# Four edits to a recurrent and attention kernel: block-wise first loads, an earlier split, a later wait, a rearranged final norm

## Chip, cores and metric

One core of one Trainium2 chip. The metric is the time of one execution in microseconds (us) on the device. TensorE does the matmuls, VectorE and ScalarE work on rows of 128 partitions, GpSimd prepares constants, and SyncE (SP) issues nearly all transfers between memory and the on-chip buffers.

## What is computed

A sequence of 256 tokens of width 1024, float32, goes through two layers and a last norm:

```python
def rms_norm(x, g):
    return x * lax.rsqrt(jnp.mean(x * x, axis=-1, keepdims=True) + NORM_EPS) * g

h = rms_norm(x, rg_norm)                       # layer 0: gated linear recurrence
proj = h @ w_in; xb, gate = halves(proj)       # 1024 -> 2 x 1024
xb = causal_depthwise_conv(xb, conv_w, conv_b) # width 4
y = rg_lru(xb, ...)                            # two block-diagonal gates, then a scan over tokens
x = x + (y * silu(gate)) @ w_out
h = rms_norm(x, at_norm)                       # layer 1: attention of 8 heads
q, k, v, gate = split(h @ w_in2)               # 1024 -> 4 x 1024
o = causal_softmax_attention(rotary(q), rotary(k), v)   # one block of 256 keys: plain causal
x = x + (o * silu(gate)) @ w_out2
out = rms_norm(x, final_norm)
```

## The kernel before

The activations stay on the chip for the whole run, with channels on partitions: `xt` holds x transposed, 8 tiles of 128 channels by 256 tokens side by side. The weights stream in as 32 chunks of 1 MB (128 partitions by 2048 words): X0 to X3 and G0 to G3 are the columns of the first projection (branch and gate, 256 columns each), O0 to O3 the rows of the first output projection, then Q, K, V, S (the gate) and P in rounds of two heads. `CHUNKS` (line 33) gives their order, which is the order of loading.

A chunk lands in one of four `raw` buffers. For a float32 result from a faster matmul format it is split in two: ScalarE rounds it to the high half (`split_hi`, line 520, work on line 529), VectorE subtracts to get the low half (`split_lo`, line 766, work on line 770). TensorE then runs three matmuls for each tile: high by high, high by low, low by high (`split3`, line 274). Before a chunk, `piece_ready` (line 279) makes TensorE wait for both halves. X0 alone is multiplied without a split, straight from `raw` (`first_project`, line 284), as two passes of plain float32. The trace gives all matmuls to line 272.

The order on each engine is written out by hand, and semaphores tie the engines together. The places that the change touches:

- The first loads (lines 192 to 196, on SP): four pieces of x and four of X0 in turn, then X1 in four pieces. x lies in memory as an array of 128 rows of 8 KB, and each 1 MB chunk too; a piece is 2 KB of each row. SP then loads on, each chunk as soon as its `raw` buffer is free.
- The convolutions of the first two rounds. ScalarE starts them with the last tap (`conv_start`, line 560, two instructions a round); VectorE adds the other three taps (`conv`, line 811, six instructions a round, line 820). Then come X2's halves on both engines. TensorE's order is G0, `gates(0)` (lines 349 to 359, 16 matmuls that wait for the first convolution), X2, `gates(1)`, X3, and so on.
- The end of layer 0 (lines 398 to 412): O0 and O1 one after the other, then O2 and O3 together, column by column, so that the result of a pair of columns is done early. VectorE adds these pairs to x (line 921). Ahead of the loop TensorE waits for both halves of O2, for both of O3 and for the last activations (`y_ready`).
- The final norm (lines 747 to 760 and 1009 to 1022). Token tiles t = 0, 1 have two halves of 512 channels each, in four accumulators. ScalarE squares and sums each (line 751) and takes the root (line 755). VectorE multiplies each by the gains (line 1016), takes the reciprocal of the root (line 1019) and scales the second half (line 1022), ScalarE scales the first half (line 760). SP writes the four quarters out (lines 216 to 222), for each t the second half first.

Of the kernel before, what the change touches and what calls it, by code (L numbers as in the profile page):

```python
# [9 lines left out]
T = 256  # L10
P = 128
KT = D // P
WARM = 12
NPIECE = 4
TT = T // P
# [12 lines left out]
CHUNK = KT * CW  # L28
# [9 lines left out]
PIECES = {0: 4, 1: 4, 2: 2}  # L38
# [10 lines left out]
def slot(n):  # L49
    return (n - 1) % NSPLIT  # L50
# [14 lines left out]
    return 16 * sum(pieces(m) == 1 for m in range(n % NRAW, n + 1, NRAW))  # L65


def build(nc, x_t, w, w_r, consts, tables, g_last, out_t):
    ctx = ExitStack()
    with ctx:  # L70
        def sb(name, cols, dt=F32):
# [8 lines left out]
        raw = [sb(f"raw{j}", CHUNK) for j in range(NRAW)]  # L80
        whi = [sb(f"whi{j}", CHUNK, F32R) for j in range(NSPLIT)]
        wlo = [sb(f"wlo{j}", CHUNK, F32R) for j in range(NSPLIT)]
        xt = sb("xt", KT * T)
# [81 lines left out]
        def piece(n, c):  # L165
            words = CHUNK // pieces(n)
            return slice(c * words, (c + 1) * words)
# [3 lines left out]
        @block.sync  # L171
        def _(sp):
            def load(n):

                if n == NRAW:
                    sp.wait_ge(x0_done, 1)
                elif n > NRAW:
                    sp.wait_ge(lo_rdy[slot(n - NRAW)], parts(n - NRAW))
                j = n % NRAW
                if n in PIECES:  # L180
                    for c in range(pieces(n)):
                        sp.dma_start(raw[j][:, piece(n, c)], w[n, :, piece(n, c)]).then_inc(piece_in[n][c], 16)
                else:
                    sp.dma_start(raw[j][:, :], w[n]).then_inc(raw_in[j], 16)

            def load_gates(r):

                if r > 1:
                    sp.wait_ge(r_done, r - 1)
                sp.dma_start(rr[:, r % 2 * GCHUNK:(r % 2 + 1) * GCHUNK], w_r[r]).then_inc(r_in[r % 2], 16)  # L190

            for c in range(NPIECE):
                at = slice(c * KT * T // NPIECE, (c + 1) * KT * T // NPIECE)
                sp.dma_start(xt[:, at], x_t[:, at]).then_inc(x_in[c], 16)
                sp.dma_start(raw[0][:, piece(0, c)], w[0, :, piece(0, c)]).then_inc(piece_in[0][c], 16)
            load(1)
            sp.dma_start(tab[:, 0:P], tables[:, 0:P]).then_inc(i_in, 16)
            load(2)
            load_gates(0)
            load(3)  # L200
            load_gates(1)
            for n in range(4, N["G2"] + 1):
                load(n)
            load_gates(2)
            load(N["G3"])
            sp.dma_start(tab[:, P:], tables[:, P:]).then_inc(t_in, 16)
            load(N["O0"])
            load_gates(3)
            for n in range(N["O1"], N["Q1"]):
                load(n)  # L210
            sp.wait_ge(ss_done, 2)
            sp.dma_start(g_bc[:, 0:D], g_last.to_broadcast([P, D])).then_inc(g_in, 16)
            for n in range(N["Q1"], len(CHUNKS)):
                load(n)

            for t in range(TT):
                for n in (1, 0):
                    sp.wait_ge(out_v if n else out_a, t + 1)
                    i = 2 * t + n
                    sp.dma_start(out_t[t * P:(t + 1) * P, n * 2 * T:(n + 1) * 2 * T],  # L220
                                 xt[:, i * 2 * T:(i + 1) * 2 * T]).then_inc(out_w, 16)
            sp.wait_ge(out_w, 4 * 16)
# [47 lines left out]
        def _(pe):  # L270
# [8 lines left out]
            def piece_ready(n, c):  # L279
                have = parts(n) - pieces(n) + c + 1  # L280
                pe.wait_ge(hi_rdy[slot(n)], have)
                pe.wait_ge(lo_rdy[slot(n)], have)
# [50 lines left out]
            def out_column(n, r, c, start=False, stop=False):  # L333
                hi, lo = whi[slot(n)], wlo[slot(n)]
                for k in range(HT):
                    o = slice(k * D + c * P, k * D + c * P + P)
                    y = slice(r * RW + k * T, r * RW + (k + 1) * T)
                    last = split3(A[c // 2][:, (c % 2) * T:(c % 2 + 1) * T], hi[:, o], lo[:, o], yhi[:, y], ylo[:, y],
                                  start and c % 2 == 0 and k == 0, stop and k == HT - 1)
                return last  # L340
# [58 lines left out]
            out_rg(1)  # L399
            n2, n3 = N["O2"], N["O3"]  # L400
            piece_ready(n2, 0)
            piece_ready(n3, 0)
            y_ready(4)
            for c in range(KT):
                l2 = out_column(n2, 2, c)
                if c == KT - 1:
                    l2.then_inc(used[slot(n2)], 1)
                l3 = out_column(n3, 3, c, stop=True)
                if c == KT - 1:
                    l3.then_inc(used[slot(n3)], 1)  # L410
                elif c % 2:
                    l3.then_inc(out_done, 1)
# [106 lines left out]
        def _(act):  # L519
            def split_hi(name, c=0):  # L520
                n = N[name]
                j = n % NRAW
                if n in PIECES:
                    act.wait_ge(piece_in[n][c], 16)
                else:
                    act.wait_ge(raw_in[j], landed(n))
                if n >= NSPLIT:
                    act.wait_ge(used[slot(n)], turns(n) - 1)
                nc.scalar.activation(whi[slot(n)][:, piece(n, c)], raw[j][:, piece(n, c)], ACT.Copy)\  # L529
                    .then_inc(hi_rdy[slot(n)], 1)  # L530
# [29 lines left out]
            def conv_start(r):  # L560
                act.wait_ge(xn_rdy, r + 1)
                if r > 1:

                    act.wait_ge(r_done, r - 1)
                    act.wait_ge(ix_rdy, r - 1)
                for m in range(HT):
                    s = slice(r % 2 * RW + m * T, r % 2 * RW + (m + 1) * T)
                    c = (r * HT + m) * NCONST + TAPS
                    nc.scalar.activation(xc[:, s], xn[:, s], ACT.Identity, bias=con[:, c:c + 1],
                                         scale=con[:, c - 1:c]).then_inc(xc_init, 1)  # L570
# [63 lines left out]
            rms(1, W[3])  # L634
            keep_rms(1, W[3])
            conv_start(0)
            conv_start(1)
            split_hi("X2")
            split_hi("X3")
            load_table(ACT.Exp)  # L640
            act.wait_ge(hb_rdy, 1)
# [105 lines left out]
            for i in range(4):  # L747
                t, half = i // 2, i % 2
                act.wait_ge(fin_done, i + 1)
                dump = (tg[:, :], qT[:, :], rnd(gs, 0), rnd(gs, 1))[i]  # L750
                nc.scalar.activation(dump, A[i][:, :], ACT.Square, accum_out=ssq[:, i:i + 1]).then_inc(ssq_rdy, 1)
                if half:
                    act.wait_ge(ssq_rdy, i + 1)
                    act.wait_ge(bias2_rdy, t + 1)
                    nc.scalar.activation(rms2[:, t:t + 1], ssq[:, i:i + 1], ACT.Sqrt, bias=bias2[:, t:t + 1],
                                         scale=1.0 / D).then_inc(rms2_rdy, 1)
                    act.wait_ge(rinv2_rdy, t + 1)
                    act.wait_ge(xg_rdy, i)
                    o = xt[:, (i - 1) * 2 * T:i * 2 * T]
                    nc.scalar.activation(o, o, ACT.Copy, scale=rinv2[:, t:t + 1]).then_inc(out_a, 1)  # L760

        @block.vector
        def _(dve):
            tt, stt, ts = nc.vector.tensor_tensor, nc.vector.scalar_tensor_tensor, nc.vector.tensor_scalar

            def split_lo(name, c=0):
                n = N[name]
                s = slot(n)
                dve.wait_ge(hi_rdy[s], parts(n) - pieces(n) + c + 1)
                tt(wlo[s][:, piece(n, c)], raw[n % NRAW][:, piece(n, c)], f(whi[s])[:, piece(n, c)], ALU.subtract)\  # L770
                    .then_inc(lo_rdy[s], 1)
# [106 lines left out]
            branch(0, W[0])  # L878
            branch(1, W[1])
            conv(0)  # L880
            conv(1)
            split_lo("X2")
            gate(0, "G0", W[2])
            split_lo("X3")
            input_gate(0)
# [124 lines left out]
            for i in range(4):  # L1010
                t, half = i // 2, i % 2
                dve.wait_ge(ssq_rdy, i + 1)
                if not half:
                    ts(bias2[:, t:t + 1], ssq[:, i:i + 1], 1.0 / D, EPS, ALU.mult, ALU.add).then_inc(bias2_rdy, 1)
                o = xt[:, i * 2 * T:(i + 1) * 2 * T]
                tt(o, A[i][:, :], g_bc[:, half * 2 * T:(half + 1) * 2 * T], ALU.mult).then_inc(xg_rdy, 1)  # L1016
                if half:
                    dve.wait_ge(rms2_rdy, t + 1)
                    nc.vector.reciprocal(rinv2[:, t:t + 1], rms2[:, t:t + 1]).then_inc(rinv2_rdy, 1)
                    dve.wait_ge(rinv2_rdy, t + 1)  # L1020
                    dve.wait_ge(xg_rdy, i + 1)
                    ts(o, o, rinv2[:, t:t + 1], None, ALU.mult).then_inc(out_v, 1)


# [54 lines left out]
```

## Time and profile before

| | us |
|---|---|
| median of 3 runs | 230.29 (230.13 to 230.30) |
| the profiled execution | 230.07 |
| its span | 228.3 |
| TensorE busy in it | 220.8 |
| VectorE busy | 167.8 |
| ScalarE busy | 137.8 |

The span goes from the first to the last recorded event of the core; the execution has 1.8 us more around it. All times in the rows are from the span's start. "PE" is TensorE's matmuls and "PEld" its weight loads, "DVE" VectorE, "ACT" ScalarE, "SPq" the sequencer of SyncE that issues transfers. A row of a timeline gives start and length in us, engine, line, operation, output and inputs, shape and how many like it were merged; in square brackets how long the engine stood idle ahead of it and what released it. Starts of matmuls are measured, their ends are modelled. The granted TensorE clock is at full speed from the first slice to the last but one.

### The profile page before, as it was taken

How to read it: one execution, taken by the hardware profiler on the slowest of the kernel's cores; microseconds unless marked ns; L12 is line 12 of the kernel's file. 1: busy time of each engine (PE TensorE's matmuls, PEld its weight loads, DVE VectorE, ACT ScalarE, POOL GpSimd, SP SyncE). 2: the span in 40 equal slices, each digit the busy share in tenths (PEclk: the TensorE clock that was granted, in tenths of full speed). 3: DMA queues.
4: the chain of work that ended last, by engine and by line, in shares of the span. 5: the costliest groups of instructions: out<-in, count | busy, mean ns of one | idle time of the engine just before them, and what ended most of it. 6: DMA issues, size and time to landing. Idle time of an engine off the chain costs nothing.

```text
span 228.3 us, 3992 instructions
## 1 busy us (share of the span) xinstructions
PE 220.8 (97%) x1616; PEld 208.8 (91%) x1616; DVE 167.8 (73%) x232; ACT 137.8 (60%) x214; POOL 14.4 (6%) x38
## 2 busy tenths in 40 slices
PE   7999989999999999999999999999999999999990
PEld 2799989999999999999999999998999999998880
DVE  2687996897978999768668799769444969557533
ACT  4692997998994995704485734836008651176344
POOL 4388000000000000000000000000000000000000
PEclk9999999999999999999999999999999999999997
DMA  5999857740564280029946437580820460000004
GB/s 138 361 416 426 336 223 300 284 175 3 184 197 174 33 337 0 0 82 376 388 171 195 175 116 264 188 327 29 278 92 0 132 238 0 3 0 0 3 0 184
DMA packets 7937, 38.96 MB, mean 171 GB/s; under 512 B 1008, under 2 KB 1136, under 8 KB 4208
## 3 DMA queue, kind: packets, MB, share of 16 engines
q1 hardware_dynamic: 7776, 38.67, 45.6%
q8 instruction: 13, 0.21, 0.4%
q10 hardware_dynamic: 144, 0.05, 0.1%
q14 instruction: 4, 0.03, 0.0%
HBM read 37.66 MB, written 1.05 MB: 170 GB/s over the span
## 4 chain that ended last, share of the span: by engine, by line
PE 80%; DVE 10%; ACT 5%; issue 3%; POOL 0%; DVEq 0%; ACTq 0%; POOLq 0%
PE work L272 62%; PE acc L272 17%; DVE wlo L770 2%; DVE xc L820 2%; PE work L441 1%; DVE hh L854 1%; ACT sq L599 1%; DVE gs L832 1%; DVE xt L1016 1%; DVE hh L848 1%; ACT whi L529 1%; PE acc L421 1%; ACT xt L760 1%; DVE gs L803 1%; ACT L537 1%
## 5 line engine op out<-in xcount | busy, mean ns | idle before, releaser
L272 PE MATMUL work<-hhi,whi 128*128 128x256 f32 x304 | 88.5, 291 | 0.6 <-DVE wlo L770 0.6
L272 PE MATMUL work<-hlo,whi 128*128 128x256 f32 x304 | 85.9, 283 | 0.0
L272 PE MATMUL work<-hhi,wlo 128*128 128x256 f32 x304 | 85.9, 283 | 0.0
L770 DVE TENSOR_TENSOR wlo<-raw,whi 128x2048 fp32r<-128x2048 f32 (+2 forms) x35 | 70.8, 2043 | 5.0 <-ACT whi L529 4.3
L529 ACT ACTIVATE whi<-raw 128x2048 fp32r<-128x2048 f32 (+2 forms) x35 | 58.9, 1708 | 3.9 <-DMA raw<-w 3.8
L272 PEld LDWEIGHTS work<-hhi,whi 128*128 128x128 f32 x304 | 58.2, 191 | 1.3 <-issue 1.0
L272 PEld LDWEIGHTS work<-hlo,whi 128*128 128x128 f32 x304 | 58.2, 192 | 0.3
L272 PEld LDWEIGHTS work<-hhi,wlo 128*128 128x128 f32 x304 | 58.2, 191 | 0.0
L688 ACT ACTIVATE ix<-work,rtok 128x256 f32<-128x256 f32 x8 | 3.4, 471 | 31.0 <-PE work L272 31.0
L272 PE MATMUL acc<-yhi,whi 128*128 128x256 f32 x64 | 18.1, 283 | 0.4 <-DVE wlo L770 0.4
L272 PE MATMUL work<-whi,hhi 128*128 128x256 f32 x64 | 18.2, 284 | 0.0
L272 PE MATMUL work<-wlo,hhi 128*128 128x256 f32 x64 | 18.1, 283 | 0.0
L272 PE MATMUL work<-whi,hlo 128*128 128x256 f32 x64 | 18.1, 283 | 0.0
L272 PE MATMUL acc<-ylo,whi 128*128 128x256 f32 x64 | 18.0, 282 | 0.0
L272 PE MATMUL acc<-yhi,wlo 128*128 128x256 f32 x64 | 18.0, 281 | 0.0
L939 DVE TENSOR_TENSOR rot<-work,cs 16x512 f32<-16x512 f32 x16 | 10.9, 681 | 3.8 <-PE work L272 3.2
L537 ACT ACT_TABLE_LOAD x10 | 12.8, 1283 | 1.3 <-PEq L1073 1.1
L618 ACT ACTIVATE yhi<-hh 128x512 fp32r<-128x512 f32 (+1 forms) x6 | 4.6, 775 | 14.1 <-DVE hh L965 13.4
L272 PE MATMUL acc<-whi,yhi 128*128 128x512 f32 x32 | 12.8, 399 | 0.0
L272 PE MATMUL acc<-whi,ylo 128*128 128x512 f32 x32 | 12.6, 395 | 0.0
L272 PE MATMUL acc<-wlo,yhi 128*128 128x512 f32 x32 | 12.6, 394 | 0.0
L272 PEld LDWEIGHTS acc<-yhi,whi 128*128 128x128 f32 x64 | 12.1, 188 | 0.6 <-issue 0.6
(115 smaller groups left out, 335.1 us busy)
## 6 DMA issues: line engine op xcount, KB each, us to landing
raw<-w SPq DMA_DIRECT2D x29, 1024.0 KB, 5.5
raw<-w SPq DMA_DIRECT2D x8, 256.0 KB, 6.6
rr<-w_r SPq DMA_DIRECT2D x4, 512.0 KB, 6.1
xt<-x_t SPq DMA_DIRECT2D x4, 256.0 KB, 6.3
raw<-w SPq DMA_DIRECT2D x2, 512.0 KB, 7.6
out_t<-xt SPq DMA_DIRECT2D x4, 256.0 KB, 2.2
sq<-g_last SPq DMA_DIRECT2D x1, 512.0 KB, 4.1
tab<-tables SPq DMA_DIRECT2D x1, 320.0 KB, 6.5
```

Source lines behind the costliest of these rows:

```text
L272: return pe.matmul(o, w_, x_, start=start, stop=stop, skip_group_check=True)
L421: pe.matmul(A[2 * t + k // 4][:, c:c + P], xt[:, k * T + t * P:k * T + t * P + P], ident, start=k % 4 == 0, stop=False, is_transpose=True, ...
L441: last = pe.transpose(W[b][:, i * P:(i + 1) * P], pr[:, s], ident)
L529: nc.scalar.activation(whi[slot(n)][:, piece(n, c)], raw[j][:, piece(n, c)], ACT.Copy)\
L537: nc.scalar.activation(warm[:, nwarm:nwarm + 1], eps[:, :], func)
L599: nc.scalar.activation(dst[:, s], tr[:, m * T:(m + 1) * T], ACT.Exp, bias=c4[:, c:c + 1], scale=c4[:, c:c + 1]).then_inc(rdy, 1)
L618: nc.scalar.activation(yhi[:, at:at + rounds * RW], src, ACT.Copy).then_inc(yhi_rdy, rounds)
L688: ins = nc.scalar.activation(vv[:, t * CW:(t + 1) * CW], W[3][:, t * CW:(t + 1) * CW], ACT.Copy, scale=rtok[:, t:t + 1])
L760: nc.scalar.activation(o, o, ACT.Copy, scale=rinv2[:, t:t + 1]).then_inc(out_a, 1)
L770: tt(wlo[s][:, piece(n, c)], raw[n % NRAW][:, piece(n, c)], f(whi[s])[:, piece(n, c)], ALU.subtract)\
L820: stt(xc[:, at + i:at + T], xn[:, at:at + T - i], con[:, c:c + 1], xc[:, at + i:at + T], ALU.mult, ALU.add).then_inc(tap_step, 1)
L939: tt(part(rot, to, HALF), part(bank, src, HALF), on_heads(src, HALF, 1), ALU.mult)\
```

## The change

SP's first loads read from a new array `first`, in which the host has laid the twelve pieces (x and X0 in turn, then X1) one behind the other, each as a whole block of 256 KB. On ScalarE and VectorE X2's split stands ahead of the second convolution. In the loop over O2 and O3 the wait for O3 stands behind the first column of O2. In the final norm VectorE no longer multiplies the second half by the gains beforehand; gains and reciprocal go into one instruction. ScalarE issues the last output transfer (t = 1, first half) itself; SP issues the other three.

```diff
@@ first loads (SP)
-                if n in PIECES:
+                if n == 1:
+                    for c in range(NPIECE):
+                        sp.dma_start(raw[1][:, piece(1, c)], first[2 * NPIECE + c]).then_inc(piece_in[1][c], 16)
+                elif n in PIECES:
...
-                sp.dma_start(xt[:, at], x_t[:, at]).then_inc(x_in[c], 16)
-                sp.dma_start(raw[0][:, piece(0, c)], w[0, :, piece(0, c)]).then_inc(piece_in[0][c], 16)
+                sp.dma_start(xt[:, at], first[2 * c]).then_inc(x_in[c], 16)
+                sp.dma_start(raw[0][:, piece(0, c)], first[2 * c + 1]).then_inc(piece_in[0][c], 16)
@@ last transfers (SP)
-                for n in (1, 0):
+                for n in (1, 0) if t < TT - 1 else (1,):
@@ O2 and O3 (TensorE)
             piece_ready(n2, 0)
-            piece_ready(n3, 0)
             y_ready(4)
             for c in range(KT):
                 l2 = out_column(n2, 2, c)
...
+                if c == 0:
+                    piece_ready(n3, 0)
                 l3 = out_column(n3, 3, c, stop=True)
@@ ScalarE
             conv_start(0)
+            split_hi("X2")
             conv_start(1)
-            split_hi("X2")
             split_hi("X3")
...
-                    act.wait_ge(xg_rdy, i)
+                    act.wait_ge(xg_rdy, t + 1)
                     o = xt[:, (i - 1) * 2 * T:i * 2 * T]
                     nc.scalar.activation(o, o, ACT.Copy, scale=rinv2[:, t:t + 1]).then_inc(out_a, 1)
+                    if t == TT - 1:
+                        act.wait_ge(out_a, TT)
+                        act.dma_start(out_t[t * P:(t + 1) * P, 0:2 * T], o).then_inc(out_w, 16)
@@ VectorE
             conv(0)
+            split_lo("X2")
             conv(1)
-            split_lo("X2")
             gate(0, "G0", W[2])
...
-                tt(o, A[i][:, :], g_bc[:, half * 2 * T:(half + 1) * 2 * T], ALU.mult).then_inc(xg_rdy, 1)
-                if half:
+                gains = g_bc[:, half * 2 * T:(half + 1) * 2 * T]
+                if not half:
+                    tt(o, A[i][:, :], gains, ALU.mult).then_inc(xg_rdy, 1)
+                else:
                     dve.wait_ge(rms2_rdy, t + 1)
                     nc.vector.reciprocal(rinv2[:, t:t + 1], rms2[:, t:t + 1]).then_inc(rinv2_rdy, 1)
                     dve.wait_ge(rinv2_rdy, t + 1)
-                    dve.wait_ge(xg_rdy, i + 1)
-                    ts(o, o, rinv2[:, t:t + 1], None, ALU.mult).then_inc(out_v, 1)
+                    stt(o, A[i][:, :], rinv2[:, t:t + 1], gains, ALU.mult, ALU.mult).then_inc(out_v, 1)
@@ host
+    def in_pieces(m):
+        return m.reshape(P, NPIECE, CHUNK // NPIECE).transpose(1, 0, 2)
...
+    first = np.stack([in_pieces(x_t), in_pieces(weights[0])], 1).reshape(2 * NPIECE, P, CHUNK // NPIECE)
     arrays = {
+        "first": np.concatenate([first, in_pieces(weights[1])]),
```

## Rows read from the trace of the kernel before

**Rows 1.** The page: TensorE's busy time, share of the span, instructions
```profile
PE 220.8 (97%) x1616; PEld 208.8 (91%) x1616; DVE 167.8 (73%) x232; ACT 137.8 (60%) x214; POOL 14.4 (6%) x38
```

**Rows 2.** Chain that ended last, in order of time: start, us, what
```profile
28.00 2.21 DVE wlo L770
...
78.92 2.21 DVE wlo L770
...
81.48 11.64 PE acc L272 x96
```

**Rows 3.** Waits of TensorE and its weight loads: total us, times, longest
```profile
PE work L272 <- DVE wlo L770: 0.6, 1, 0.6
PE acc L272 <- DVE wlo L770: 0.4, 1, 0.4
...
PEld work L272 <- DMA raw<-w: 0.4, 1, 0.4
```

**Rows 4.** Timeline of TensorE: gates of rounds 0 and 1, projection behind each
```profile
26.13 1.24 PE L272 MATMUL acc<-xc,rr 128*128 128x256 f32 x5
...
30.54 0.28 PE L272 MATMUL work<-hlo,whi 128*128 128x256 f32 x1
...
36.17 1.02 PE L272 MATMUL acc<-xc,rr 128*128 128x256 f32 x4
...
39.74 0.28 PE L272 MATMUL work<-hlo,whi 128*128 128x256 f32 x1
```

**Rows 5.** Timeline of TensorE from O1's last matmul to O2's second
```profile
80.82 0.28 PE L272 MATMUL acc<-yhi,wlo 128*128 128x256 f32 x1
...
81.68 0.28 PE L272 MATMUL acc<-ylo,whi 128*128 128x256 f32 x1
```

**Rows 6.** Timelines of VectorE and ScalarE around the first two convolutions
```profile
23.08 4.91 DVE L820 SCALAR_TENSOR_TENSOR xc<-xn,cg,xc 128x255 f32<-128x255 f32 x12
...
22.45 2.08 ACT L569 ACTIVATE xc<-xn,cg 128x256 f32<-128x256 f32 x4 [0.76 <-DVE xn L803]
24.43 3.69 ACT L529 ACTIVATE whi<-raw 128x2048 fp32r<-128x2048 f32 x2
```

**Rows 7.** Timelines of VectorE and ScalarE, waits at 55 and 90 us
```profile
54.78 0.69 DVE L803 TENSOR_TENSOR gs<-work,rinv 128x512 f32<-128x512 f32 x1 [1.47 <-PE work L272]
...
90.31 0.69 DVE L921 TENSOR_TENSOR xt<-acc,xt 128x512 f32<-128x512 f32 x1 [0.38 <-PE acc L272]
...
55.51 0.63 ACT L576 ACTIVATE tg<-gs 128x512 f32<-128x512 f32 x1 [1.00 <-DVE gs L803]
```

**Rows 8.** TensorE around 8 us; busy us by stretch, last column GB/s moved
```profile
8.07 0.38 PE L272 MATMUL work<-hh,raw 128*128 128x256 f32 x1
...
9.02 0.38 PE L272 MATMUL work<-hh,raw 128*128 128x256 f32 x1
...
4.25:6.50 2.25, 2.25 (x7) 1.05 (x6) 1.43 (x4) 1.43 (x3) 1.28 (x4) 1.00 0.76 168
...
9.00:14.00 5.00, 5.00 (x25) 4.41 (x24) 4.44 (x12) 4.88 (x12) 4.01 (x7) 1.00 1.05 402
```

**Rows 9.** Timelines of VectorE and ScalarE in the final norm
```profile
224.51 0.15 DVE L1019 RECIPROCAL rinv<-rms 128x1 f32<-128x1 f32 x1
224.70 0.49 DVE L1022 TENSOR_SCALAR xt<-xt,rinv 128x512 f32<-128x512 f32 x1
...
223.90 0.29 ACT L755 ACTIVATE rms<-ssq,bias 128x1 f32<-128x1 f32 x1
224.69 0.72 ACT L760 ACTIVATE xt<-xt,rinv 128x512 f32<-128x512 f32 x1 [0.50 <-DVE rinv L1019]
```

**Rows 10.** Issues and us to landing of the last transfers; line 965's ns
```profile
225.21 0.33 SPq L220 DMA_DIRECT2D out_t<-xt  x1
out_t<-xt SPq DMA_DIRECT2D x1, 256.0 KB, 2.0
...
225.59 0.43 SPq L220 DMA_DIRECT2D out_t<-xt  x1
out_t<-xt SPq DMA_DIRECT2D x1, 256.0 KB, 2.3
...
L965 DVE SCALAR_TENSOR_TENSOR hh<-work,gs x4: 684/692/692, 126.4 to 212.7; 128x512 f32<-128x512 f32 x4
```

More of the change, by code:

```diff
@@ L65, in landed, with build @@
     return 16 * sum(pieces(m) == 1 for m in range(n % NRAW, n + 1, NRAW))
-def build(nc, x_t, w, w_r, consts, tables, g_last, out_t):
+def build(nc, first, w, w_r, consts, tables, g_last, out_t):
     ctx = ExitStack()
@@ L1060 @@
     causal = np.where(np.tril(np.ones((P, P), bool)), f32(0), f32(-3e38)).astype(f32)
+    x_t = np.asarray(x)[0].T.reshape(KT, P, T).transpose(1, 0, 2).reshape(P, KT * T)
+    def in_pieces(m):
+        return m.reshape(P, NPIECE, CHUNK // NPIECE).transpose(1, 0, 2)
+    first = np.stack([in_pieces(x_t), in_pieces(weights[0])], 1).reshape(2 * NPIECE, P, CHUNK // NPIECE)
     arrays = {
-        "x_t": np.asarray(x)[0].T.reshape(KT, P, T).transpose(1, 0, 2).reshape(P, KT * T),
+        "first": np.concatenate([first, in_pieces(weights[1])]),
         "w": weights,
```

## The prediction

> **What bounds the kernel now.** I read the page first: TensorE is busy 97% of the span [rows 1]. So the time is TensorE's list of matmuls plus the places where that list stands still, plus what lies before its first matmul and behind its last. Then I read the chain of waits for the places where it leaves TensorE [rows 2], and the waits of TensorE and of its weight loads [rows 3]. There are three stops: a first-stage stop for a transfer into `raw`, a stop for the low half of X2, and one for the low half of O3. The waits say 0.4, 0.6 and 0.4 us. These are too small, since the ends of pipelined matmuls are modelled; so I read the timeline of TensorE on both sides of each stop and compared start with start [rows 4, 5, 8]. Last I read the tail, where TensorE is done and ScalarE, VectorE and the output transfers follow one another [rows 9, 10]. The change has one part for each of these four places.
>
> **X2 split ahead of the second convolution.** Today VectorE runs both convolutions, 12 instructions from 23.08 on for 4.91 us [rows 6], and then the low half of X2, 28.00 + 2.21 = 30.21 [rows 2]. TensorE has done the gates of round 0 by then and stands. After the change the first six convolution instructions end at 23.08 + 4.91/2 = 25.5. ScalarE takes 2.08/2 = 1.04 for the first two starts from 22.45, and then X2's high half, half of 3.69: done by 25.35 [rows 6]. VectorE therefore doesn't wait for it, and X2's low half is ready at 25.5 + 2.2 = 27.7. Without the stop, TensorE wants it some 3.2 us after the gates began: in round 1 the gates begin at 36.17, and the second matmul of the projection behind them starts at 39.74, 3.57 later. In round 0 it is 26.13 to 30.54, 4.41 [rows 4]. The stop is worth 4.41 - 3.57 = **0.84 us**; the waits' 0.60 is its lower end [rows 3]. I take 0.84, from equal work in the next round.
> What is moved past: on ScalarE the second pair of starts goes behind X2's high half and ends near 26.4; the second convolution wants it at 27.7. On VectorE that convolution ends at 30.2 instead of 27.9, and its only reader, the gates of round 1, come on TensorE some 9 us later at 36.17 - 0.84 = 35.3. What follows on both engines (gate G0 on VectorE, X3's high half on ScalarE) starts when it does now, since the same work stands ahead of it. The transfer behind X2's low half (G3) still queues behind one that waits for the gates of round 0. So the cost is nothing; the cover is 5 us of TensorE work.
>
> **O3's wait one column on.** The last matmul ahead of O2 starts at 80.82, the second of O2 at 81.68, 0.86 [rows 5]. The 96 matmuls of this chunk take 11.64 us, 0.12 each [rows 2], so without a stop it would be 0.24. The stop is worth **0.62 us** (0.39 by the waits' own idle time). O2's first column is six matmuls, 0.73 us. TensorE would reach O3's first matmul at 80.82 + 0.12 + 0.73 = 81.67, and O3's low half ends at 78.92 + 2.21 = 81.13 [rows 2]. There is 0.5 us to spare.
>
> **Does the first gain live until the second?** Between them the chain runs on VectorE and ScalarE. If these did not come earlier as TensorE does, O3's low half would be late again. At the point where TensorE hands over to them, VectorE has waited 1.47 us for TensorE and ScalarE 1.00 us for VectorE [rows 7]. Both can follow a shift of 0.84 in full. Behind O3, VectorE waits 0.38 us for the third pair of columns [rows 7], so of 0.62 it follows by 0.38 there. The last pair has more room, and the first step of Q0 wants the first pair. Behind this, waits are for TensorE's own results or for transfers released by them, and move along. TensorE shows no further stop [rows 3].
>
> **First loads as whole blocks.** TensorE's matmuls in this stage start 0.215 us apart ((1.24 - 0.38)/4 in the first line of [rows 4]). From 8.07 to 9.02 there are three steps, 0.65, and it took 0.95 [rows 8]. So the stop for X0's second piece is worth 0.30 us, and no more is to be had: before it TensorE is busy with warm-up matmuls, behind it the pieces arrive ahead of their use. The second pair of pieces is late because between 4.25 and 6.5 the transfers moved 168 GB/s [rows 8]. Is the layout to blame? The later pieces, still 2 KB of every 8 KB row, went at 402 GB/s [rows 8]. The slow spell follows the clock and not the layout, so I take 0 of 0 to 0.30. The loss side: up to 0.3, if a block reaches TensorE as much later.
> The Trainium skill has a rule the other way ("DMA: Bandwidth & Descriptors", "Latency and other measured facts"): HBM rows at a large power-of-two pitch load slowly, and tiles should be laid out contiguously. Its measured pitches begin at 512 KiB; carried down to the 8 KiB of these loads, it would make all 0.30 us come back. The 402 GB/s at the same pitch speaks against that.
>
> **The other end of the final norm.** For the second half row VectorE multiplies by the gains (line 1016) ahead of the reciprocal, which starts at 224.51. The root that it needs ends at 223.90 + 0.29 = 224.19 [rows 9]. After the change the multiply is folded into the last instruction, and the reciprocal starts near 224.23. The scalings started 0.19 after it [rows 9], so now at 224.42. VectorE's is no longer 0.49 but like line 965, 0.69 [rows 10]: end 225.11 against 225.19. ScalarE's ends at 224.42 + 0.72 = 225.14 against 225.41. The two last transfers are then issued at once from two queues, not at 225.21 and 225.59. One might book the 0.38 us between these. But the first lands 2.0 after its issue, at 227.2, and the second 2.3 after, at 227.9 [rows 10]: 0.7 apart, since both move on the same DMA engines. With both issued at once the second still lands 0.7 after the first, and the first gains 0.08. I take **0.08 us**, bounds -0.1 (a ScalarE queue with a longer start) and 0.38.
> The Trainium skill says of this, in the same page's "Rules for kernel authors", that spreading transfers over issuing engines brings no bandwidth and saves issue time alone. By that the 0.38 of issue time would be saved; by the landings it is not, as the second transfer waits for the first.
>
> **The sum.** 0.84 + 0.62 + 0 + 0.08 = 1.54 us. The profiled execution took 230.07 (span 228.3), so it would take 228.53. It lies 0.22 under the median 230.29 of the runs, which gives 228.75.
>
> **Rivals.**
> (a) The blocks do end the slow spell: 0.30 more, 228.45. For it: the layout is the one thing that sets these eight pieces apart from whole-chunk loads. Against it: the speed of the later pieces. Chance 0.3.
> (b) The gain is partly eaten. If VectorE and ScalarE did not follow at all, O3's low half would come at 81.13 and TensorE would want it at 81.67 - 0.84 = 80.83: 0.3 us of idle time, which costs 0.5 at the ratio of this place (0.62 for 0.39), 229.25. If only the waits' modelled idle times come back, 0.60 + 0.39 gives 229.3. Against it stand the two waits of [rows 7] and the start-to-start count. Chance 0.13.
> (c) Slower. The blocks put what 16 DMA engines read at one time close together, and the 168 GB/s of the spell hold for all eight pieces. Then 2.1 MB from about 2 us on take 12.5 us, the last quarter of X0 comes at 14.5 instead of being used at 12.0 (the second quarter's 8.6 + two quarters of 8 x 0.215 = 1.7 us), and 2.5 us less 1.54 make 231.25. It turns the result around only if the pieces stay under some 175 GB/s. Chance 0.03.
> (d) The change doesn't do what it says: TensorE stops at X2 for another reason (its high half late on ScalarE). The margin is 25.5 against 25.35, but even 1 us late would be covered. Chance 0.04, 229.6.
>
> **How the numbers follow.** The forecast, 228.75, has 0.5, (a) 0.3, (b) 0.13, (c) 0.03, (d) 0.04. The range goes from (a) with most of the 0.38 of the tail, 228.2, to (d), 229.6. About 0.2% (0.46 us) can be told from no change: faster is all under 229.83, which holds the forecast, (a) and (b) and most of (d), 0.92; the same 0.05; slower 0.03.
>
> **What will show it.** Right: no wait of TensorE for line 770 at all; 3.57 us from the gates of round 0 to the second matmul of X2; a low half of O3 that ends under 0.73 us after O2's first matmul; last landings 0.7 apart. For the blocks: the weight loads' wait for `raw` (0 by (a), about 0.4 by the forecast) and the GB/s between 4.25 and 6.5. Wrong: a new wait of TensorE between 50 and 95 us, or a last transfer that lands more than 0.2 us earlier behind the last matmul.

## The result

The changed kernel takes 227.62 us in the median of six runs, against 230.30 for the kernel before; the ratio is 0.9883 (95% interval 0.9855 to 0.9912). That is 2.7 us less where 1.5 were forecast, and outside the stated range of 228.2 to 229.6. Its runs scatter from 227.12 to 228.75, where the kernel before lay between 230.13 and 230.34 beside it; in the later measurements that one scattered too, from 229.53 to 231.66. The profiled execution took 227.38, and its span is 2.7 us shorter.

From the page of the changed kernel, its span and busy times (answer to [rows 1]), and the waits of its TensorE, all of them, and of its weight loads (answer to [rows 3]):

```profile
span 225.6 us, 3990 instructions
...
PE 219.0 (97%) x1616; PEld 208.4 (92%) x1616; DVE 167.2 (74%) x230; ACT 138.0 (61%) x214; POOL 14.6 (6%) x38
```
```profile
PE work L276 <- POOL zeros L230: 1.3, 1, 1.3
...
PEld work L276 <- issue: 2.1, 8, 0.3
PEld work L276 <- POOL zeros L230: 1.3, 1, 1.3
```

All three stops of [rows 3] are gone. But a removed stop of the first stage was booked at 0.30 at most. Where the rest lies shows the timeline of TensorE, first of the changed kernel (answers to [rows 4, 5, 8]), then of the kernel before with lines that were not shown:

```profile
1.30 4.31 PE L276 MATMUL work<-zeros 128*128 128x512 bf16 x12 [1.30 <-POOL zeros L230]
5.44 3.62 PE L276 MATMUL work<-hh,raw 128*128 128x256 f32 x16
...
12.47 0.28 PE L276 MATMUL work<-hlo,whi 128*128 128x256 f32 x1
...
24.72 0.59 PE L276 MATMUL acc<-xc,rr 128*128 128x256 f32 x2
...
28.29 0.28 PE L276 MATMUL work<-hlo,whi 128*128 128x256 f32 x1
...
78.58 0.28 PE L276 MATMUL acc<-yhi,wlo 128*128 128x256 f32 x1
...
78.82 0.28 PE L276 MATMUL acc<-ylo,whi 128*128 128x256 f32 x1
...
219.87 0.40 PE L276 MATMUL acc<-whi,ylo 128*128 128x512 f32 x1
```
```profile
1.30 5.30 PE L272 MATMUL work<-zeros 128*128 128x512 bf16 x12 [1.30 <-POOL zeros L226]
6.40 3.86 PE L272 MATMUL work<-hh,raw 128*128 128x256 f32 x15
...
13.88 0.28 PE L272 MATMUL work<-hlo,whi 128*128 128x256 f32 x1
...
222.74 0.40 PE L272 MATMUL acc<-whi,ylo 128*128 128x512 f32 x1
```

X1's second matmul comes 13.88 - 12.47 = 1.41 us earlier. From there to X2's second it is 15.82 instead of 16.66 ([rows 4]: 30.54 - 13.88), 0.84 less. From O1's last matmul to O2's second it is 0.24 instead of 0.86, 0.62 less. The three sum to 2.87, and so much earlier is the last matmul (222.74 - 219.87). Of this the tail gives back 0.17.

The first stage gained twice. X0 starts at 5.44 instead of 6.40, though both kernels run the same twelve warm-up matmuls from 1.30 on: these took 4.31 us and not 5.30. And from X0's first matmul to X1's second it is 7.03 us instead of 7.48, without a stop: 0.30 of this is the stop of [rows 8], and about 0.15 comes from X0's first matmul, which still ran at half pace before. The traffic of the two kernels from 4.25 to 9 us, last column GB/s; the changed one first (in the shorter stretch of [rows 8], 4.25 to 6.5, it is 310 against 168):

```profile
4.25:9.00 4.75, 4.75 (x23) 3.78 (x22) 4.13 (x13) 4.24 (x11) 2.67 (x6) 1.00 0.99 354
```
```profile
4.25:9.00 4.75, 4.72 (x16) 2.91 (x15) 2.61 (x8) 2.61 (x6) 1.28 (x4) 1.00 0.89 274
```

The tail of the changed kernel, timelines and last two landings (answers to [rows 9, 10]):

```profile
221.42 0.16 DVE L1029 RECIPROCAL rinv<-rms 128x1 f32<-128x1 f32 x1 [0.51 <-ACT rms L760]
221.62 0.75 DVE L1031 SCALAR_TENSOR_TENSOR xt<-acc,rinv,sq 128x512 f32<-128x512 f32 x1
...
221.62 0.72 ACT L765 ACTIVATE xt<-xt,rinv 128x512 f32<-128x512 f32 x1 [0.30 <-DVE rinv L1029]
...
222.37 0.38 ACTq L768 DMA_DIRECT2D out_t<-xt  x1
...
222.40 0.33 SPq L224 DMA_DIRECT2D out_t<-xt  x1
...
out_t<-xt ACTq DMA_DIRECT2D x1, 256.0 KB, 2.6
out_t<-xt SPq DMA_DIRECT2D x1, 256.0 KB, 2.8
```

VectorE's last instruction ends 2.50 us after the last matmul's start (222.37 - 219.87), where it was 2.45 (225.19 - 222.74). The two transfers are issued together, and land after 2.6 and 2.8 us where they took 2.0 and 2.3. So they land 0.2 us apart (222.37 + 2.6 and 222.40 + 2.8), where they were 0.7 apart.

### The profile page after: what moved, and what is told of

Read it like the earlier page. It is cut to its first block, busy times and chain, and to the rows that moved or that the text cites. A ratio compares the mean times of both kernels' runs of the same rounds, so it can differ in the third digit from the quotient of the medians.

```text
span 225.6 us, 3990 instructions
## 1 busy us (share of the span) xinstructions
PE 219.0 (97%) x1616; PEld 208.4 (92%) x1616; DVE 167.2 (74%) x230; ACT 138.0 (61%) x214; POOL 14.6 (6%) x38
## 4 chain that ended last, share of the span: by engine, by line
PE 97%; DVE 0%; issue 0%; ACT 0%; POOL 0%; DVEq 0%; POOLq 0%
PE work L276 71%; PE acc L276 25%; PE work L446 1%; PE acc L426 1%; DVE xt L1031 0%; POOL zeros L230 0%; ACT rms L760 0%; ACT gs L756 0%; DVE rinv L1029 0%; DVEq L1028 0%; POOLq L1089 0%
## 5 line engine op out<-in xcount | busy, mean ns | idle before, releaser
L276 PEld LDWEIGHTS work<-wlo,hhi 128*128 128x128 f32 x64 | 12.3, 192 | 0.0
```

What stands on the lines that cost most here:

```text
L276: return pe.matmul(o, w_, x_, start=start, stop=stop, skip_group_check=True)
```

## The experiments

The times of one kernel scatter by up to 2 us here, so steps are read from the profiles, and the times beside them. All first-stage figures in one table, worked out from each kernel's timeline of TensorE and its traffic from 4.25 to 9 us. "Strided" means rows of a tensor 8 KB apart, of which a piece takes 2 KB. X1 is strided where x and X0 are read as before (before, e6, e5, e1) and in blocks in all other runs.

| run | x | X0 | warm-ups | GB/s | X0's first matmul | X1's second | between |
|---|---|---|---|---|---|---|---|
| before | strided | strided | 12 | 274 | 6.40 | 13.88 | 7.48 |
| e6 | strided | strided | 12 | 285 | 6.39 | 13.72 | 7.33 |
| e5 | strided | strided | 12 | 304 | 6.39 | 13.57 | 7.17 |
| e1 | strided | strided | 12 | 289 | 5.31 | 13.33 | 8.02 |
| e10 | strided, own array | strided, own array | 12 | 270 | 5.70 | 13.86 | 8.16 |
| e7 | rows 10 KB apart | rows 10 KB apart | 12 | 353 | 5.93 | 12.95 | 7.03 |
| e9 | blocks | strided | 12 | 346 | 6.10 | 13.12 | 7.03 |
| e13 | strided | blocks | 12 | 348 | 6.09 | 13.12 | 7.03 |
| changed | blocks | blocks | 12 | 354 | 5.44 | 12.47 | 7.03 |
| e4 | blocks | blocks | 12 | 352 | 5.29 | 12.32 | 7.03 |
| e2 | blocks | blocks | 12 | 347 | 5.99 | 13.02 | 7.03 |
| e14 (the changed kernel again) | blocks | blocks | 12 | 349 | 6.16 | 13.18 | 7.03 |
| e3 | blocks | blocks | 8 | 351 | 4.69 | 12.24 | 7.55 |
| e8 | blocks | blocks | 8 | 351 | 4.52 | 11.54 | 7.03 |
| e12 | blocks | blocks | 6 | 355 | 4.25 | 11.58 | 7.33 |
| e15 | blocks | blocks | 6 | 353 | 4.16 | 11.65 | 7.49 |
| e11 | blocks | blocks | 0 | 356 | 4.57 | 13.11 | 8.54 |

**Are the blocks what moves the first stage?** e1 is the changed kernel with its first loads as before:

```diff
-                sp.dma_start(xt[:, at], first[2 * c]).then_inc(x_in[c], 16)
-                sp.dma_start(raw[0][:, piece(0, c)], first[2 * c + 1]).then_inc(piece_in[0][c], 16)
+                sp.dma_start(xt[:, at], x_t[:, at]).then_inc(x_in[c], 16)
+                sp.dma_start(raw[0][:, piece(0, c)], w[0, :, piece(0, c)]).then_inc(piece_in[0][c], 16)
```

> The changed kernel with the first loads as before (2 KB of each 8 KB row); the other three parts stay. Theory 1, the whole blocks are what moves the first stage: the slow spell is back (about 170 GB/s between 4.25 and 6.5 us, it was 310 with blocks), X0's second piece lands at about 8.4 us instead of 6.7, and the time is 230.3 less the two removed stops of TensorE, 0.84 and 0.62: about 228.8 to 229.0, with little spread between runs. Theory 2, the slow spell is chance and not layout: some 310 GB/s or more in that stretch, and about 227.6 as with blocks.

Measured: 228.75 us (228.23 to 228.84), ratio 0.9931 (0.9908 to 0.9955). Its traffic, and its TensorE:

```profile
4.25:9.00 4.75, 4.13 (x19) 2.70 (x17) 3.17 (x10) 3.18 (x8) 1.41 (x5) 1.00 0.94 289
```
```profile
1.30 4.08 PE L273 MATMUL work<-zeros 128*128 128x512 bf16 x12 [1.30 <-POOL zeros L227]
5.31 1.99 PE L273 MATMUL work<-hh,raw 128*128 128x256 f32 x8
7.92 1.99 PE L273 MATMUL work<-hh,raw 128*128 128x256 f32 x8 [0.62 <-DMA raw<-w]
```

The warm-ups were quick in this execution too, 4.08 us, and X0 began at 5.31. It brought little: TensorE stood still for the second piece, and X1's second matmul came at 13.33. So quick warm-ups are not the doing of the blocks; what the blocks do is let them count.

e2 is the other way round, the kernel before with the blocks alone (and X1 and the host's part as in the change):

```diff
-                sp.dma_start(xt[:, at], x_t[:, at]).then_inc(x_in[c], 16)
-                sp.dma_start(raw[0][:, piece(0, c)], w[0, :, piece(0, c)]).then_inc(piece_in[0][c], 16)
+                sp.dma_start(xt[:, at], first[2 * c]).then_inc(x_in[c], 16)
+                sp.dma_start(raw[0][:, piece(0, c)], first[2 * c + 1]).then_inc(piece_in[0][c], 16)
...
```

> The kernel before with the first loads as whole blocks, nothing else changed. Theory 1: the first stage gains what it gained in the changed kernel, 1.4 us when the matmuls go over from one every 0.43 us to one every 0.21 us at about 4.5 us, and only some 0.3 when they do so at about 6.7 us or later; so between 228.9 and 230.0, with a spread of about a microsecond between runs, as the changed kernel has (227.1 to 228.75). The stops at X2 and O3 stay, 0.6 and 0.4 us of waiting. Theory 2: 230.3, as before.

Measured: 229.24 us (228.70 to 230.03), ratio 0.9953 (0.9931 to 0.9975): inside what theory 1 allowed. The traffic is at 347 GB/s, there is no stop for X0, and the stops at X2 and O3 are there with 0.6 and 0.4 us. Theory 2 falls by both runs.

**What of the layout?** e7 leaves X1 in blocks and lays x and X0 out in an array of their own, as rows of 8 KB every 10 KB; e10 is its control, the same array with rows every 8 KB:

```diff
+    wide = np.zeros((2, P, CHUNK + CHUNK // NPIECE), f32)   # e10: (2, P, CHUNK)
+    wide[0, :, :CHUNK], wide[1, :, :CHUNK] = x_t, weights[0]
-                sp.dma_start(xt[:, at], first[2 * c])
+                sp.dma_start(xt[:, at], wide[0, :, at])
-                sp.dma_start(raw[0][:, piece(0, c)], first[2 * c + 1])
+                sp.dma_start(raw[0][:, piece(0, c)], wide[1, :, piece(0, c)])
```

> The changed kernel with x and X0 laid out in memory as rows of 8 KB again, but a row begins every 10 KB instead of every 8 KB; X1 stays in blocks. If the slow spell comes from the pitch (rows of the same piece at a power of two from each other), it is gone: 300 GB/s or more between 4.25 and 6.5 us, X0's second piece at about 6.7, time about 227.6. If it comes from the piece not being one whole block, it is there: about 170 to 200 GB/s, X0's second piece at about 8, time about 228.8.

> The control of the run with rows 10 KB apart: x and X0 in the same array of their own, but rows 8 KB apart. If the pitch made the difference there, the slow spell is back (170 to 240 GB/s between 4.25 and 6.5 us) and the time is 228.6 to 229. If it was the array of their own (other addresses than x and w have), the spell stays away, 300 GB/s or more.

The traffic of e7, then of e10:

```profile
4.25:9.00 4.75, 4.75 (x21) 3.45 (x20) 4.43 (x15) 4.54 (x12) 3.06 (x6) 1.00 1.01 353
```
```profile
4.25:9.00 4.75, 4.44 (x19) 3.00 (x18) 2.72 (x8) 2.82 (x7) 3.02 (x6) 1.00 0.96 270
```

With 2 KB more between rows the traffic is that of the blocks, and X0 runs without a stop (7.03 between). In the control TensorE waits twice for `raw`, as with the strided loads. A whole block isn't needed; rows 10 KB apart do as well (no other distance was run). The times agree less clearly: 228.59 (227.86 to 228.78) for e7 and 228.84 (228.56 to 229.04) for e10, so e7 missed its 227.6 except in the profiled execution, 227.86. The traffic in the stretch from 4.25 to 6.5 alone, which the expectation named, is 352 in e7 and 265 in e10, whose slow spell lasted longer (274 up to 9 us).

e9 and e13 put one of the two tensors back into strided rows.

```diff
-                sp.dma_start(raw[0][:, piece(0, c)], first[2 * c + 1])        # e9
+                sp.dma_start(raw[0][:, piece(0, c)], w[0, :, piece(0, c)])
-                sp.dma_start(xt[:, at], first[2 * c])                         # e13
+                sp.dma_start(xt[:, at], x_t[:, at])
```

> The changed kernel with x in whole blocks and X0 as rows of 8 KB again (X1 stays in blocks). If either tensor at the 8 KB pitch is enough for the slow spell, some 170 to 240 GB/s between 4.25 and 6.5 us and X0's second piece near 8 us. If it takes both at the same pitch at once, the spell is gone: 300 GB/s or more.

> The changed kernel with X0 and X1 in whole blocks and x as rows of 8 KB again. X0 in such rows beside x in blocks moved 346 GB/s from 4.25 to 9 us, both in such rows 270 to 304. If x in such rows is the cause, this run is at 270 to 304 and X0's second piece stops TensorE again, time near 228.8. If it takes both together, it is at 345 to 355 and near 228.

Measured: 346 and 348 GB/s, no stop for X0 in either, 228.06 us (227.71 to 228.40) and 228.21 us (227.75 to 228.30). In the stretch that the expectation for e9 named, 4.25 to 6.5, e9 moved 287, between its two answers. Five executions with both tensors strided moved 270 to 304 GB/s from 4.25 to 9 us; twelve with one or none of them so 346 to 356.

But that stretch leaves out the first loads. Traffic from 2 to 4.25 us, of the changed kernel, e9 and e13:

```profile
2.00:4.25 2.25, 2.25 (x6) 0.76 (x5) 0.32 (x2) 0.97 (x3) 0.27 (x1) 1.00 0.99 320
```
```profile
2.00:4.25 2.25, 2.25 (x6) 0.76 (x5) 0.46 (x2) 1.11 (x4) 0.41 (x2) 1.00 0.96 233
```
```profile
2.00:4.25 2.25, 2.25 (x6) 0.76 (x5) 0.00 (x0) 0.65 (x2) 0.00 (x0) 1.00 0.75 213
```

Here one strided tensor is as slow as two (248 before, 250 in e1). X0's last piece lands at 10.1 us in e9 and 10.6 in e13, against 9.4 in the changed kernel and 11.1 before. So one strided tensor costs part of the delay, not none. X0 began at 6.10 and 6.09 in these two executions, late enough to wait for nothing. An estimate: with e4's start, 5.29, TensorE would want X0's second piece 8 x 0.215 us later, at 7.0, and in e9 it landed near 7.4. And e13 lost 0.14 us ahead of G0 (15.87 to 16.37, where the changed kernel has 15.22 to 15.59), whose first low half VectorE ended only at 16.27. With both strided the spell lasts longest. Reading in turn is not enough to bring it about: in the kernel before, the last pieces of x and X0, still in turn and strided, landed 0.7 us apart from 9 us on, at 401 GB/s from 9.0 to 11.1. What in the memory makes the start slow was not seen.

**The two stops.** On the kernel before, e5 has the X2 part alone and e6 the O3 part alone:

```diff
             conv_start(0)
+            split_hi("X2")
             conv_start(1)
-            split_hi("X2")
...
             conv(0)
+            split_lo("X2")
             conv(1)
-            split_lo("X2")
```
```diff
-            piece_ready(n3, 0)
             y_ready(4)
...
+                if c == 0:
+                    piece_ready(n3, 0)
                 l3 = out_column(n3, 3, c, stop=True)
```

> The kernel before with X2 split ahead of the second convolution on ScalarE and VectorE, nothing else. By the prediction's step: TensorE's stop at X2 goes, 3.57 us from the first matmul of the gates of round 0 to the second matmul of X2 instead of 4.41, and the last matmul comes 0.84 us earlier behind the first stage. The stop at O3 must stay (0.4 us of waiting) and not grow by the 0.84, if VectorE and ScalarE follow TensorE as [rows 7] lets them. Rival: they don't follow, the stop at O3 grows to about 1.2 us, and the gain is nearly nothing. About 229.4 by the first, 230.2 by the second.

> The kernel before with the wait for O3 behind the first column of O2, nothing else. By the prediction's step: no wait of TensorE there, 0.24 us from the last matmul ahead of O2 to O2's second instead of 0.86, and 0.62 us less from there to the last matmul. The stop at X2 stays (0.6 us of waiting). Rival: the stop moves on by a column and costs the same. About 229.6 by the first, 230.2 by the second.

TensorE of e5, around the gates of round 0, and its waits; then the waits of e6:

```profile
25.82 0.38 PE L272 MATMUL acc<-xc,rr 128*128 128x256 f32 x1
...
29.39 0.28 PE L272 MATMUL work<-hlo,whi 128*128 128x256 f32 x1
```
```profile
PE work L272 <- POOL zeros L226: 1.3, 1, 1.3
PE acc L272 <- DVE wlo L770: 0.4, 1, 0.4
```
```profile
PE work L272 <- POOL zeros L226: 1.3, 1, 1.3
PE work L272 <- DVE wlo L771: 0.6, 1, 0.6
```

29.39 - 25.82 is 3.57, as forecast, and the stop at O3 did not grow, so VectorE and ScalarE did follow. From X1's second matmul to the last one it is 208.03 us in e5 (13.57 to 221.60) and 208.22 in e6 (13.72 to 221.94), against 208.86 before: 0.83 and 0.64. The times are 229.22 (228.95 to 230.06), ratio 0.9950 (0.9931 to 0.9969), and 230.26 (228.86 to 230.90), ratio 0.9985 (0.9962 to 1.0007): for e6 the time alone tells nothing, its profile does.

**The tail.** On the changed kernel, e4 lets SP issue all four output transfers and keeps the folded multiply; e8 has that, the final norm of the kernel before, and 8 warm-ups:

```diff
-                for n in (1, 0) if t < TT - 1 else (1,):
+                for n in (1, 0):
...
-                    if t == TT - 1:
-                        act.wait_ge(out_a, TT)
-                        act.dma_start(out_t[t * P:(t + 1) * P, 0:2 * T], o).then_inc(out_w, 16)
```
```diff
-                    stt(o, A[i][:, :], rinv2[:, t:t + 1], gains, ALU.mult, ALU.mult).then_inc(out_v, 1)
+                    dve.wait_ge(xg_rdy, i + 1)
+                    ts(o, o, rinv2[:, t:t + 1], None, ALU.mult).then_inc(out_v, 1)
...
-WARM = 12
+WARM = 8
```

> The changed kernel with all four output transfers issued by SP again; the folded multiply stays. In the changed kernel the last landing came 5.32 us after the start of the last matmul, against 5.16 before: the tail got 0.17 us longer, not 0.08 shorter. If issuing the last two transfers at once from two queues does that (they share the DMA engines and both land late, 2.6 and 2.8 us after the issue), the last landing comes about 5.1 after the last matmul's start, 0.2 us earlier than in the changed kernel. If the folded multiply does it, nothing changes. In the total time the spread of the first stage hides most of this, so the profile decides.

> The changed kernel with 8 warm-up matmuls and the final norm and output transfers of the kernel before (multiply by the gains ahead of the reciprocal, SP issues all four). If the rearranged final norm costs time rather than saves it, the span ends 5.54 us after the start of the last matmul as before, not 5.71 as in the changed kernel: 0.17 us better than 8 warm-ups with the new final norm (227.06), about 226.9. Rival: the longer tail is chance of a run, then it stays at 5.7.

The last matmul of e4 and its last two landings, and the last matmul of e8:

```profile
219.72 0.40 PE L276 MATMUL acc<-whi,ylo 128*128 128x512 f32 x1
...
out_t<-xt SPq DMA_DIRECT2D x1, 256.0 KB, 2.0
...
out_t<-xt SPq DMA_DIRECT2D x1, 256.0 KB, 2.3
```
```profile
219.02 0.40 PE L276 MATMUL acc<-whi,ylo 128*128 128x512 f32 x1
```

The spans end at 225.34 and 224.57. So from the last matmul's start to the end it is 5.71 us in the changed kernel (and 5.71 in e14, 5.72 in e3), 5.62 in e4, 5.55 in e8, 5.54 in the kernel before. That the new final norm is the longer one is shown: eight executions with it, both queues included, have 5.61 to 5.72, eight with the old one 5.54 to 5.57. How the 0.17 splits is not: e4, with one queue, has 5.62, but so do two executions with both queues (5.61 in e10, 5.62 in e13). About 0.08 goes to the folded multiply, and the second queue costs up to 0.1. The times, 227.78 (227.14 to 228.17) and 227.23 (226.32 to 227.47, no better than e3's below), could not have shown this.

**Warm-ups.** e3, e12 and e11 change one number, to 8, 6 and 0; e3 in the changed kernel, the others in e8.

```diff
-WARM = 12
+WARM = 8
```

> The changed kernel with 8 warm-up matmuls instead of 12. If X0's start now hangs on the warm-ups, and these on when TensorE's clock rises, X0 starts at about 4.7 us in every run instead of 5.4 (early rise) to 6.4 (late rise). Early rise: 0.3 to 0.7 us faster than the changed kernel, with a new wait for X0's second piece, which lands at 6.7. Late rise: matmuls 0.43 us apart until then, but useful ones, up to 0.8 us faster. So about 227.0 in the median and less spread. Rival: the transfers already limit this stage, so it stays at 227.6; or fewer warm-ups put the rise off, and it gets slower, 228 and more.

> The same with 6 warm-up matmuls, which end near 3.9 us, ahead of the first data at about 4.4. If X0's start is bound by its data now, it starts near 4.4 instead of 4.5 to 4.7 with 8, 0 to 0.3 us faster: about 227.0. If the short pause of TensorE puts the clock's rise off, slower: 227.5 and more.

> The kernel with blocks, the earlier split, the later wait, the final norm as before, and no warm-up matmuls at all. If TensorE's clock rises at a time of its own, whatever TensorE does before, X0 starts near 4.4 us and its matmuls go from one every 0.43 us to one every 0.21 us between 4 and 7 us, as in the other runs: no slower than with 8 warm-ups, 227.2. If it rises only a while after matmuls begin (in the runs so far it rose 2.7 to 5.4 us after the first), it rises between 7 and 10 us, X0 takes up to 3 us longer, and the time is 228.5 to 230.

Measured: e3 227.06 (226.49 to 227.96), e12 226.96 (226.35 to 227.62), e11 228.33 (227.85 to 229.15). TensorE of e11, then of e12:

```profile
4.57 5.13 PE L276 MATMUL work<-hh,raw 128*128 128x256 f32 x16 [4.57 <-DMA raw<-first]
```
```profile
1.30 2.74 PE L276 MATMUL work<-zeros 128*128 128x512 bf16 x6 [1.30 <-POOL zeros L230]
4.25 3.92 PE L276 MATMUL work<-hh,raw 128*128 128x256 f32 x16 [0.21 <-DMA raw<-first]
```

Without warm-ups X0's first sixteen matmuls take 5.13 us instead of 3.62: the warm-ups are needed, but twelve are more than the data wait for. With six, X0 starts as soon as its data are there.

e14 and e15 are the changed kernel and the version with six warm-ups and the old final norm, side by side.

> The changed kernel once more, beside the next one on the same chip. 227.1 to 228.75 again, by when TensorE's clock rises; 3.57 us from the gates of round 0 to X2's second matmul, and 5.7 us from the last matmul's start to the end of the span.

> Blocks, the earlier split and the later wait, with 6 warm-up matmuls and the final norm of the kernel before, once more. The tail is worth 0.16 us and the earlier start of X0 0.5 to 0.9 us against the changed kernel, so about 0.7 to 1.0 us faster than the run beside it. Rival: the two scatter so widely that nothing can be told, or the earlier start is given back as a wait for X0's pieces.

Measured: e14 228.32 (227.70 to 228.79), ratio to the kernel before 0.9917 (0.9897 to 0.9938); e15 226.88 (226.55 to 227.29), ratio 0.9856 (0.9834 to 0.9877). The two ranges do not touch: e15 is 1.4 us faster than the changed kernel, more than the 0.7 to 1.0 expected, and 3.2 faster than the kernel before. In its profile X0 starts 2.00 us earlier than in e14 (4.16 against 6.16) and X1's second matmul comes 1.53 earlier (11.65 against 13.18): about 0.5 is given back at X0's first matmuls, where the weight loads wait for a piece and TensorE still runs at half pace. Numbers of warm-ups between none and six were not run.

## Why the prediction was wrong

**X2 split ahead of the second convolution: right.** 0.84 forecast; 0.84 in the changed kernel, 0.83 alone. The start-to-start count over equal work was the right price, the 0.60 of the waits too low.

**O3's wait one column on: right.** 0.62 forecast; 0.62, and 0.64 alone. VectorE and ScalarE followed as [rows 7] had it: VectorE's 1.47 us of waiting at 54.78 shrank to 0.64 in the changed kernel and ScalarE's 1.00 to 0.17.

```profile
52.54 0.69 DVE L811 TENSOR_TENSOR gs<-work,rinv 128x512 f32<-128x512 f32 x1 [0.64 <-PE work L276]
...
53.27 0.63 ACT L581 ACTIVATE tg<-gs 128x512 f32<-128x512 f32 x1 [0.17 <-DVE gs L811]
```

**First loads as whole blocks: this step failed,** in both its halves; 0 us was taken and 0.30 called the most, and the profile shows 1.41. "The slow spell follows the clock and not the layout" was wrong. It was concluded from one fact, that later pieces with the same rows moved at 402 GB/s. That shows that such rows can be fast later, not that they are innocent at the start: e1, e2, e7 and e10 show that the layout is the cause there, and e9 and e13 that one strided tensor already slows the first loads, two more so. Rival (a) named this, at 0.3, and its 0.30 was the right size of the stop alone. The rule of the Trainium skill that stood beside it ("DMA: Bandwidth & Descriptors", "Latency and other measured facts") names distances between rows from 512 KiB on and, as a remedy, a few KiB more between rows or contiguous tiles; at 8 KiB both remedies worked here (353 and 354 GB/s against 270 to 304).

And "no more is to be had: before it TensorE is busy with warm-up matmuls" took the end of the warm-ups as fixed. The line of the kernel before says otherwise if one divides: twelve matmuls of 512 columns over 5.1 us, from 1.30 to X0's start at 6.40, are one every 0.43 us, 1.2 GHz; at 2.4 GHz they would be twice as dense, as the last ones in the changed kernel are. (The granted-clock column reads full speed from the start there, and so did the account of the kernel before; the pace of the warm-ups shows otherwise.) How early X0 can start hangs on the moment at which the clock doubled, near 6.7 us in that execution, when all warm-ups were through, and near 4.5 in the changed one. With the old layout an early moment is mostly lost on the late pieces (e1); with blocks it is gained in full.

So the 1.41 holds two things. At like moments of the clock, 4.0 us in e1 and 4.2 in e4, the layout alone is worth 13.33 - 12.32 = 1.01. The early clock alone was worth 0.55 with the old layout (13.88 before, 13.33 in e1). (These sum to 1.56 and not 1.41 because X0 starts 0.15 earlier in e4 than in the changed kernel.) That the profiled changed kernel had it was luck, not the edit's doing. The moment would explain the scatter as well, though only profiled executions show the moment: from X0's first matmul on, those with blocks and twelve warm-ups all take 7.03 us, and that first matmul lies anywhere from 5.29 to 6.16. In e14, where it was 6.16, the kernel took 228.10, and the median beside it was 228.32, inside the range; in the first measurement it was 227.62, below. The mistake was a cap on a gain, and it came from reading how busy TensorE was and not how fast.

**The final norm: wrong in sign, by little.** 0.08 us gained was forecast, 0.17 lost measured. The reciprocal came 0.22 earlier and not 0.28, the folded instruction takes 0.75 and not the 0.69 of line 965, and two queues at once cost up to 0.1 where nothing was booked (the bound was -0.1). That no 0.38 was to be had from issuing together was right, but not for the reason given: the second transfer did not wait for the first and land 0.7 behind it, the two landed 0.2 apart. The rule of the Trainium skill ("DMA: Bandwidth & Descriptors", "Rules for kernel authors") that spreading transfers over issuing engines brings no bandwidth agrees: from the first issue to the last landing it is 2.8 us here and was 2.7 (225.21 to 227.9).

## What to carry to other kernels

A cap on what an edit can gain needs the same care as the gain: what stands ahead of the removed wait may itself be able to move, here warm-up matmuls at half pace. Compare the pace of equal matmuls ahead of calling TensorE busy, and count stops start to start over the same work elsewhere. For the first loads of a kernel, try pieces laid out whole, or rows with 2 KB more between them, against rows 8 KB apart. And when a gain hangs on a moment that moves from execution to execution, compare executions in which it came alike.

## What the runs showed of the hardware

TensorE's clock doubled at another moment in each execution, also of the same code (4.5 us in the changed kernel, 5.9 in e14): with the same warm-ups from 1.30 us on, matmuls were 0.43 us apart until anything from 4.0 us (e1) to 6.7 (before), while the granted-clock column of the profile reads 1.00 from the start in both. Without warm-ups it came near 7.5 (e11), after X0's first matmuls. The Trainium skill ("TensorE: Matmul & The Clock Gate", "Part 1: The HAM clock gate") says that the gate's rhythm runs free of the kernel's start and that the moment varies by 500 ns either way; that it varies without a change of code agrees, but here the earliest and the latest lie 2.7 us apart.

Strided rows of 2 KB every 8 KB were slow in the first microseconds alone: 270 to 304 GB/s from 4.25 to 9 us with both tensors so, against 346 to 356; with one of them so, 213 and 233 from 2 to 4.25 us against 320 with blocks. Later the same rows came at 402 [rows 8]. Two last transfers issued at once from two queues ended the span 5.71 us after the last matmul's start, against 5.62 for the same two issued one behind the other from one queue (e4); two executions out of eight with two queues did as well as that.
